# The gate z·sigmoid(z) built from exp(-z), add, reciprocal and product instead of one Silu activation

### What is the reference?

```python
def encoder_layer(h, norm_w, w_in, ..., w_out, rope_tabs):      # h: (B, N, 2048)
    u = rms_norm(h, norm_w) @ w_in                               # 2048 x 6656
    qa, ka, va, za, qb, kb, vb, zb = split(u)
    ...
    ya = global_gqa(qa, ka, va) * jax.nn.silu(za)                # 8 heads, all keys
    ...
    yb = neighbourhood_attention(qb, kb, vb, rpb) * jax.nn.silu(zb)   # 8 heads, 8x16 window
    y = concatenate([ya, yb]) @ w_out
    return h + y
```

### What was edited?

ScalarE writes exp(-z) to one of two new f32 buffers of 128 x 256. VectorE then does three instructions in a row on it, each waiting for the one before: minimum with 1e30 and add 1, reciprocal, and the product with z read from PSUM. The last one frees the bank. The waits that guarded the gate's destination move to the product, and the exponentials of branch A wait for the evictions listed before them.

```diff
         if it["what"] == "z":
-            P.add("zev", it, **{f"ev{pu}": 1})
+            P.add("zev", it, ze=1, zs=2, **{f"ev{pu}": 1})
...
+        ze = [place(f"ze{i}", [128, 256], F32, o_x + 20992 + 1024 * i) for i in range(2)]
...
                 elif kind == "zev":
                     ac.wait_ge("proj", s["proj"])
-                    if s["dst"] == "ZGB":
-                        ac.wait_ge("xtr", s["xtr_free"])
-                        dst = ZGB[s["hp"] % 2][:, s["j"], :]
-                    else:
-                        ac.wait_ge("xtr", at("xtr"))
-                        dst = OGA[:, s["j"], s["hp"] * 256:(s["hp"] + 1) * 256]
-                    ACTE.activation(out=dst, in_=proj_bank(s["pu"])[:, 0:256], func=ACT.Silu).then_inc(sem[f"ev{s['pu']}"], 1)
+                    ac.wait_ge("xtr", at("xtr"))
+                    ACTE.activation(out=ze[s["pu"]][:], in_=proj_bank(s["pu"])[:, 0:256], func=ACT.Exp, scale=-1.0).then_inc(sem["ze"], 1)
...
                 elif kind == "aexp":
                     p = s["i"] % 3
                     ac.wait_ge("asc", s["asc"])
+                    ac.wait_ge("ev0", at("ev0"))
+                    ac.wait_ge("ev1", at("ev1"))
...
+                elif kind == "zev":
+                    e = ze[s["pu"]]
+                    if s["dst"] == "ZGB":
+                        dst = ZGB[s["hp"] % 2][:, s["j"], :]
+                    else:
+                        dst = OGA[:, s["j"], s["hp"] * 256:(s["hp"] + 1) * 256]
+                    dv.wait_ge("ze", at("ze") + 1)
+                    DVE.tensor_scalar(out=e[:], in0=e[:], scalar1=1e30, scalar2=1.0, op0=ALU.min, op1=ALU.add).then_inc(sem["zs"], 1)
+                    dv.wait_ge("zs", at("zs") + 1)
+                    DVE.reciprocal(out=e[:], in_=e[:]).then_inc(sem["zs"], 1)
+                    dv.wait_ge("zs", at("zs") + 2)
+                    dv.wait_ge("xtr", s["xtr_free"] if s["dst"] == "ZGB" else at("xtr"))
+                    DVE.tensor_tensor(out=dst, in0=proj_bank(s["pu"])[:, 0:256], in1=e[:], op=ALU.mult).then_inc(sem[f"ev{s['pu']}"], 1)
```

More of the change, by code:

```diff
@@ L437, in build_program @@
         names = ["dc", "dcp", "ini", "iniA", "dwk", "xst", "xb", "xtr", "pr0", "pr1", "pr2", "proj", "ev0", "ev1", "vev", "qst", "qp", "qr",
-                 "qt", "ttr", "tcp", "sc", "bex", "pv", "rl", "og", "asc", "oev"]
+                 "qt", "ttr", "tcp", "sc", "bex", "pv", "rl", "og", "asc", "oev", "ze", "zs"]
         names += [f"{n}{i}" for n in ("dxf", "dw", "dbias") for i in range(2)] + [f"{n}{i}" for n in ("drope", "dxr", "dout") for i in range(4)]
```

### Where does the old version spend its time?

One profiled execution on the slowest core, in us unless ns is written; L12 is line 12 of the kernel. 1 busy time (PEld: TensorE's weight loads), 2 busy tenths in 40 slices (PEclk: granted clock), 3 DMA queues, 4 the chain that ended last, 5 costly groups with the idle time before them and its releaser, 6 DMA issues.

```text
span 2695.1 us, 59173 instructions; the slowest of 8 cores (2667.6 to 2695.1 us)
## 1 busy us (share of the span) xinstructions
PE 2309.5 (86%) x20948; PEld 1678.6 (62%) x20948; DVE 1113.6 (41%) x2225; ACT 1511.3 (56%) x3271; POOL 549.0 (20%) x973
## 2 busy tenths in 40 slices
PE   3897979589999789999999957799797778799988
PEld 2786867444444576555555535688686645585577
DVE  5643545489998630000000013334454357702222
ACT  3444454477776337999999911124444445339900
POOL 0000000068888740000000000000000038710000
PEclk9998989699999999999999978999898889999999
DMA  8673343166664551000000078865443214560079
GB/s 197 132 109 58 52 62 48 35 226 231 233 234 172 91 83 17 1 1 2 1 2 1 2 150 194 175 105 71 58 56 50 32 52 108 93 81 2 2 155 190
DMA packets 209953, 240.13 MB, mean 89 GB/s; under 512 B 9472, under 2 KB 196608, under 8 KB 196608
## 3 DMA queue, kind: packets, MB, share of 16 engines
q0 software_dynamic: 137520, 83.92, 23.8%
q1 hardware_dynamic: 53712, 135.63, 15.5%
q10 hardware_dynamic: 18432, 16.79, 1.8%
HBM read 303.44 MB, written 16.78 MB: 119 GB/s over the span
## 4 chain that ended last, share of the span: by engine, by line
PE 58%; DMA 13%; DVE 9%; issue 7%; ACT 7%; POOL 5%; DVEq 0%; ACTq 0%; SPq 0%; POOLq 0%
PE psA L822 15%; PE psB L822 14%; PE psB L872 13%; PE psA L859 10%; DMA xf<-xall 3%; DMA ws<-w_out 3%; POOL wt L558 3%; PE psA L798 2%; DVE xb L667 2%; DMA y<-ysb 2%; ACT xb L582 2%; ACT PTB L618 2%; DMA xres<-xloc_p 1%; POOL wxg L549 1%; PE psA L848 1%
## 5 line engine op out<-in xcount | busy, mean ns | idle before, releaser
L626 ACT ACTIVATE PT<-psA,negc 128x1024 bf16<-128x1024 f32 x640 | 649.9, 1186 | 7.5 <-PE psA L859 5.1
L872 PEld LDWEIGHTS psB<-VAE,PT 128*128 128x128 bf16 (+1 forms) x5248 | 316.8, 97 | 274.4 <-issue 251.6
L822 PE MATMUL psB<-ws,xnT 128*128 128x256 bf16 x3584 | 445.7, 279 | 24.8 <-ACT ZGB L612 20.2
L822 PE MATMUL psA<-ws,xnT 128*128 128x256 bf16 x3584 | 446.2, 280 | 20.1 <-ACT ZGB L612 19.7
L872 PE MATMUL psB<-VAE,PT 128*128 128x129 bf16 (+1 forms) x5248 | 407.6, 219 | 19.8 <-DVE OE L766 12.6
L822 PEld LDWEIGHTS psB<-ws,xnT 128*128 128x128 bf16 x3584 | 350.3, 100 | 77.6 <-issue 30.3
L822 PEld LDWEIGHTS psA<-ws,xnT 128*128 128x128 bf16 x3584 | 351.3, 100 | 72.7 <-issue 24.6
L859 PE MATMUL psA<-QTA,KAT 128*128 128x512 bf16 (+1 forms) x1312 | 394.5, 381 | 0.6 <-ACT OGA L612 0.6
L599 ACT ACTIVATE junk<-wk 128x128 bf16<-128x128 f32 x612 | 184.1, 301 | 259.9 <-DVE wk L695 251.9
L766 DVE COPY OE<-psB 128x516 f32<-128x516 f32 x32 | 22.3, 696 | 706.9 <-PE psB L872 706.9
L582 ACT ACTIVATE xb<-xf 128x2048 bf16<-128x2048 f32 x93 | 177.6, 1910 | 212.1 <-PE psA L798 64.8
(11 more groups left out here) (86 smaller groups left out, 2535.4 us busy)
## 6 DMA issues: line engine op xcount, KB each, us to landing
xf<-xall SPq DMA_DIRECT2D x64, 1024.0 KB, 5.6
ws<-w_in POOLq DMA_DIRECT2D x48, 1024.0 KB, 9.7
ws<-w_out POOLq DMA_DIRECT2D x16, 1024.0 KB, 15.4
y<-ysb ACTq DMA_DIRECT2D x128, 128.0 KB, 5.9
xf<-xloc_p SPq DMA_DIRECT2D x13, 1024.0 KB, 5.1
xf<-xloc_s SPq DMA_DIRECT2D x10, 1024.0 KB, 10.5
rope<-rope_p SPq DMA_DIRECT2D x65, 128.0 KB, 5.5
xres<-xloc_p SPq DMA_DIRECT2D x64, 128.0 KB, 7.0
```

The source lines that it names most:

```text
L626: ACTE.activation(out=PT[p][:].rearrange("p (a n) -> p a n", a=2), in_=psA[:, 2 * pr:2 * pr + 2, :], func=ACT.Exp, bias=negc[:, 0:1]).then ...
L822: ins = PE.matmul(proj_bank(pu)[:, 0:n], lhsT=lhs, rhs=w[:, c, :], start=(c == 0), stop=(c == 15))
L872: ins = PE.matmul(pso(j), lhsT=pt[:m, i * 512 + j * 128:i * 512 + (j + 1) * 128], rhs=VAE[:m, c, g, 0:129], start=(s["u"] == 0 and i == 0 ...
```

### How long did it take before?

| | |
|---|---|
| median time | 2691.62 us (2688.99 to 2769.77) |
| profiled execution, its time and the span of its slowest core | 2696.19 us, span 2695.1 us |
| busy: PE, VectorE, ScalarE, GpSimd | 2309.5, 1113.6, 1511.3, 549.0 us |
| gate activation on ScalarE | 128 times, 384 ns |
| activation table loads ahead of a gate activation | 25, 1283 ns each |
| activation table loads ahead of a `bexp` | 23, 1283 ns each |
| granted TensorE clock, 970 to 1029 us (A's gates of the prompt) | 1.00; PE busy 56.47 of 59.00 us |
| granted TensorE clock, 230 to 265.6 us (gates of B amid attention) | 0.84; PE busy 21.76 of 35.60 us |

### What happened to the run time?

The kernel now needs 3.7% more time.

The changed kernel takes 2792.56 us in the median (2784.31 to 2830.68 in 4 runs); beside it the kernel before took 2690.3 us. The ratio is 1.0371, with a 95% interval of 1.0328 to 1.0414: about 100 us slower. In the run of 2830.68 us the cores of one die were granted a lower clock than the others (0.91 to 0.92 against 0.95); ratios compare runs without this. The profiled execution took 2784.31 us, and the slowest of its cores 2783.3 us.

A forecast was written before the change was run, and what follows sets the result against it. VectorE, at 2.6 to 3.1 us a tile, was to set the pace in rows of gates: near 90 us lost there, about 10 us gained amid attention, sum plus 80 us, giving 2772 us, range 2670 to 2835 us.

The forecast's parts named there:

- slower the likeliest case: Whole kernel: slower by over 2% had chance 0.63, against 0.26 for within 2% and 0.11 for faster by over 2%.
- the reciprocal's cost in the rows of gates: Gates of A and of B outside attention: VectorE sets the pace, 80 gates lose about 1.1 us each, near 90 us.
- the gain from the table loads: Six interleaved stages: some 48 loads of 1.28 us removed, mostly on the path, 8 or 9 us a stage, about 50 us.
- the cost of the VectorE steps amid attention: Interleaved stages: 8 tiles of 2.8 us plus attention's VectorE work about fill the loads' time, leaving about 10 of 50 us.
- a gain of 10 us: Interleaved stages, net: the 50 us from removed loads shrink to about 10 us, still a gain.
- The reciprocal's time: VectorE, each gate tile: about 6 ns a column from 161 and 178 ns, stretched to 256 columns, 1.6 to 2.2 us.

### Why was the prediction right?

The prediction was 2772 us, in a range of 2670 to 2835 us, and slower the likeliest case; 2792.56 us was measured. The main term of its sum, the reciprocal's cost in the rows of gates, held in mechanism and in size. Two other terms, the gain from the table loads and the cost of the VectorE steps amid attention, were each about 40 us too small and nearly cancelled. Amid attention even the sign was wrong: a gain of 10 us was forecast, and 33 us were lost (152.1 to 184.7 us). Outside the gate stages 29 us came back, which the sum had put at nothing. So that the number came this near is partly luck.

The main cause of the measured outcome is the reciprocal on VectorE: 1753 ns for each tile of 128 x 256, 128 times. With a plain operation of 335 ns in its place and all else as in the changed kernel, the kernel took 0.9944 (0.9902 to 0.9986) of the time before; with it, 1.0371 (1.0328 to 1.0414). That step, about 115 us, is more than the whole loss. The rest of the balance: dropping the table loads gave 87 us, and three VectorE steps with their handovers, all three plain, took 72 us of it back.

- **The reciprocal's time.** It was read from two tiny cases of the kernel before, 161 ns for one column and 178 ns for four, as about 6 ns a column, and stretched to 1.6 to 2.2 us. It measured 1.753 us, which is (1753 - 178) / 252 = 6.25 ns a column. The slope came from a difference of 17 ns between two reciprocals of which one read PSUM and one SBUF, so its closeness is partly luck; that it was several times dearer than a plain operation was sound.
- **The gates in a row.** A loss of near 90 us was forecast for 80 tiles, since VectorE would need 2.6 to 3.1 us a tile against a projection's 1.75 us. Projections came 2.66 us apart (VectorE's own round from add to add was 2.59 us at the shortest), and the stages of A and of B outside attention lost 69 and 24 us, 93 us together.
- **The value of the table loads: mis-sized.** About 50 us were forecast, for six stages. With Exp put in place of Silu in the kernel before, and nothing else changed, the time fell to 0.9678 of before, by 87 us. The six stages gave 53 us, as forecast. The sum put the loads elsewhere at nothing: 20 of the 50 stood outside these stages, and 35 us went there. Their own time is 25.7 us; what made up the other 9 us was not looked into. In one stage amid attention six loads of 1.283 us (7.7 us) came out, but the stage was 10 us shorter, for TensorE was granted 0.87 of its clock there with the loads, waiting 3 us at a time, and 1.00 without them; its busy time fell by 2.2 us, which is the difference. The 0.87 is a mean of stretches at 1.00, the 2.4 GHz level, and at 0.50, the 1.2 GHz level: it was 0.50 from 241 to 243 us, just after a wait of 3.14 us.
- **The chain amid attention: mis-sized.** There the new VectorE work was to eat about 40 of the loads' 50 us, since its time would just fill the stage. Against the kernel with Exp alone it added 85 us in these stages (99.3 to 184.7 us). The step that failed was to add up VectorE's busy time; these stages are paced by a chain through three engines: VectorE's attention sum, ScalarE's exponential of it, then the gate's exponential in the same queue, then add, reciprocal and product. VectorE was idle meanwhile, 0.93 us at a time, waiting for ScalarE, and busy for only 24.4 of 32.0 us in such a stage. With the product moved ahead of the reciprocal, so that VectorE's work nearly stayed and the bank was freed earlier, the stages fell to 150.0 us, which shows the chain. The time for which the reciprocal occupies VectorE counts too: with a plain operation in its place they took 127.4 us. So the 85 us are about 28 for three plain steps, 23 for the longer occupation of VectorE and 35 for the reciprocal's place ahead of the bank's release. With Silu kept and the chain added, TensorE waited 5.80 us, the chain's 3.09 us and two loads, and the kernel took 1.0654 of before.

What was not separated: in the kernel that frees the bank first, one handover a tile is gone as well, so the shares of 23 and 35 us above are rough, and 29 us less outside the gate stages is put down to the loads there only because Exp alone gives 35 us in the same place. The change also added waits on ScalarE, ahead of branch A's exponentials; they had no run of their own, but with a plain operation for the reciprocal they were all there, and the kernel was no slower than before.

### What carries over to other kernels?

Before an operation moves to VectorE, read its time per column from two sizes of it in the trace, and give it a wide range if they are small: two tiny reciprocals, 161 and 178 ns, gave 1.6 to 2.2 us here for the 1.75 us of a large one. Count the plain steps too: without the reciprocal the change came out about even (0.9944 of before), where dropping the table loads alone gave 0.9678. Then compare the time per tile with the period of what it serves: 2.47 us against 1.75 us decided the rows of gates. And where engines hand one tile on in turn, lengthen the chain from the tile's start to the release of its buffer, not the busy sum, and put last in it what does not need the buffer.

### What did the runs show of the hardware?

- Removing 50 table loads of 1.283 us (64 us) saved 87 us. In the stages amid attention the surplus was TensorE's clock, which had fallen after its waits: in one of them 0.87 was granted with the loads and 1.00 without, and TensorE's busy time fell from 17.91 to 15.73 us.
- A load followed the exponential before it with no visible gap: that one ended at 268.24 + 0.94 = 269.18 us, the load began at 269.19 and the gate's function at 270.49. So the switch took 1.31 us. The Trainium skill, page "ScalarE: Activation LUTs", section "What ACT_TABLE_LOAD costs", gives 1283 ns for the load, as here, and about 1380 ns more for a drain, which this trace does not show.
- The in-place add on 128 x 256 took 296 ns and the product with one operand in PSUM 425 ns, against 1753 ns for the reciprocal, which so costs four to six times as much as a plain operation of the same shape.
